# PEER experts: where the softmax, the last lookup and the token splits stand between route and experts

### Which function is being tuned?

```python
def peer_ffn(h, wq, subkeys, u_tab, v_tab):
    ...
        q = (xb @ wq).reshape(nt, P_HEADS, 2, P_QDIM // 2)
        s = jnp.einsum('thcd,hckd->thck', q, subkeys).astype(jnp.float32)
        s1, i1 = lax.top_k(s[:, :, 0], P_TOPK)
        s2, i2 = lax.top_k(s[:, :, 1], P_TOPK)
        cand_s = (s1[..., :, None] + s2[..., None, :]).reshape(nt, P_HEADS, P_TOPK * P_TOPK)
        cand_i = (i1[..., :, None] * P_NKEYS + i2[..., None, :]).reshape(nt, P_HEADS, P_TOPK * P_TOPK)
        top_s, pos = lax.top_k(cand_s, P_TOPK)
        idx = jnp.take_along_axis(cand_i, pos, axis=-1)
        gate = jax.nn.softmax(top_s, axis=-1).astype(xb.dtype)
        u = jnp.take(u_tab, idx, axis=0)
        act = jax.nn.gelu(jnp.einsum('thkd,td->thk', u, xb), approximate=False) * gate
        vv = jnp.take(v_tab, idx, axis=0)
        return jnp.einsum('thk,thkd->td', act, vv)
```

### What does the change do?

Softmax's maximum is subtracted before the last head's lookup. VectorE does the row half of that lookup itself, and GpSimd only the column half. ScalarE takes all of the copies of `h_nat`. `h_hi` is made of pieces of free buffers: five of its eight parts are in `gate` and are written during the route, three in `hT`; `h_lo` is written in place. The splits of the first expert tables stand ahead of the softmax's exponential. TensorE waits for each part of `h` by itself, runs two groups before the first `values`, and that one starts its sums with `start=True` instead of adding to banks filled with zeros. `acc` moves to `arena` and is zeroed after the first eight gathers are issued.

```diff
-        h_hi = rounded("h_hi", [P, KD, TD], "arena", 0)
-        h_lo = rounded("h_lo", [P, KD, TD], "hT", 0)
+        hT_r = rounded("hT_r", [P, KD, T], "hT", 0)
+        gate_r = rounded("gate_r", [P, 5, TD], "gate", 0)
+        h_lo = [hT_r[:, k, T0:T] for k in range(KD)]
+        h_hi = [gate_r[:, k, :] for k in range(5)] + [hT_r[:, 2 * k:2 * k + 2, 0:TD // 2] for k in range(3)]
+        def like(ap, k):
+            return ap if k < 5 else ap.rearrange("p (a n) -> p a n", a=2)
...
-        acc = gate[:, 0]
+        acc = arena[:, 0:NS * D].rearrange("p (s d) -> p s d", s=NS)
... TensorE, dense
+                            if first and j == 0:
+                                pe.wait_ge(sem["h_split"], KD * l + k + 1)
...
-                                              start=False, stop=(closes and j == GROUP - 1 and i == 2), skip_group_check=True)
+                                              start=(opens and j == 0 and i == 0),
+                                              stop=(closes and j == GROUP - 1 and i == 2), skip_group_check=True)
...
-                pe.wait_ge(sem["h_split"], KD * (l + 1))
-                experts(0, n0)
+                experts(0, n0, first=True)
+                experts(1, n0 + 1)
                 copied()
-                for out in outs_at:
-                    mm(out, const[0:1, C_SEL + P:C_SEL + 2 * P], const[0:1, 0:512], start=True, stop=False, skip_group_check=True)
-                with pe.Fori(0, NG // 2 - 1) as i:
+                values(0, n0, opens=True)
+                experts(0, n0 + 2)
+                values(1, n0 + 1)
+                with pe.Fori(0, NG // 2 - 2) as i:
... ScalarE, route
+            def leading(k):
+                do(R(h_hi[k]), like(hT[:, k, T0:T], k), ACT.Copy).then_inc(sem["h_led"], 1)
...
+                for k in range(5):
+                    leading(k)
+                first_tables(l)
+                do(sinks[:, 0:1], vecs[:, S_SINK:S_SINK + 1], ACT.Exp)
                 act.wait_ge(*me.due("gate_in"))
                 give(do(fin_v, fin_v, ACT.Exp), "gate_exp")
-                for half in range(2):
-                    copy_a(h_nat[:, 1, 512 * half:512 * half + 512])
+                for s in range(NS):
+                    for half in range(2):
+                        copy_a(h_nat[:, s, 512 * half:512 * half + 512])
... ScalarE, dense
+                for k in range(5, KD):
+                    leading(k)
                 for b in range(2):
                     act.wait_ge(sem[f"stage_out{b}"], 16 + 16 * (l + 1) * NB // 2)
-                for k in range(KD):
-                    do(R(h_hi[:, k, :]), hT[:, k, T0:T], ACT.Copy).then_inc(sem["h_led"], 1)
... GpSimd, lookups
-                    for w in range(2):
+                    kinds = (0, 1) if h + 1 < NH else (1,)
+                    for w in kinds:
... GpSimd, gathers
-                nc.gpsimd.memset(acc, 0.0).then_inc(sem["acc_zero"], 1)
...
+                        if step == GATHERS:
+                            nc.gpsimd.memset(acc, 0.0).then_inc(sem["acc_zero"], 1)
... VectorE, route
+                        if h + 1 == NH:
+                            link(V.tensor_copy(sums40, fv3[:, :, 0]))
+                            give(tt(fv3, fv3, bc(sums40, TOPK, 2), ALU.subtract), "gate_in")
...
+                            give(tt(*by_col), "places_ready")
+                            link(tt(*by_row))
+                            link(tt(hot[h % 2][:, 0], hot[h % 2][:, 0], bc(steps_, TOPK, 2), ALU.mult))
+                            link(V.tensor_reduce(pick3[:, 0, :, TOPK * h:TOPK * (h + 1)], hot[h % 2][:, 0], AX.X, ALU.add))
...
-                dve.wait_ge(sem["looked_up"], (l + 1) * NH)
-                link(V.tensor_copy(sums40, fv3[:, :, 0]))
-                give(tt(fv3, fv3, bc(sums40, TOPK, 2), ALU.subtract), "gate_in")
                 dve.wait_ge(*me.due("gate_exp"))
                 link(V.tensor_reduce(sums40, fv3, AX.X, ALU.add))
                 link(V.reciprocal(sums40, sums40))
+                dve.wait_ge(sem["looked_up"], (l + 1) * NH)
```

More of the change, by code:

```diff
@@ L800, in route @@
                     last.then_inc(sem["d_full"], 1)
-                for half in range(2):
-                    for s, opened, full in ((0, open_d, "d_full"), (1, open_a, "a_full")):
-                        out = opened()
+                for s in range(NS):
+                    for half in range(2):
+                        out = open_a()
                         for k in range(4):
                             last = tr(out[:, P * k:P * (k + 1)], hT[:, 4 * half + k, P * s:P * (s + 1)], ident)
-                        last.then_inc(sem[full], 1)
+                        last.then_inc(sem["a_full"], 1)
                 mark(("nat", l))
@@ L823, in dense, with experts @@
             def dense(l):
-                def experts(b, n):
+                def experts(b, n, first=False):
                     pe.wait_ge(sem["u_split"], n)
@@ L828, in experts, with values @@
                         pe.wait_ge(sem["gelu_done"], (n - 1) * GROUP + (j + 1))
+                        out = pair[:, j, 0:TD]
                         for k in range(KD):
+                            if first and j == 0:
+                                pe.wait_ge(sem["h_split"], KD * l + k + 1)
                             for i, (u, h) in enumerate(((u_hi, h_hi), (u_hi, h_lo), (u_lo, h_hi))):
-                                last = mm(pair[:, j, 0:TD], R(u[b][:, P * (KD * j + k):P * (KD * j + k + 1)]), R(h[:, k, :]),
-                                          start=(k == 0 and i == 0), stop=(k == KD - 1 and i == 2))
+                                last = mm(like(out, k if h is h_hi else 0), R(u[b][:, P * (KD * j + k):P * (KD * j + k + 1)]),
+                                          R(h[k]), start=(k == 0 and i == 0), stop=(k == KD - 1 and i == 2))
                         last.then_inc(sem["h_full"], 1)
-                def values(b, n, closes=False):
+                def values(b, n, closes=False, opens=False):
                     pe.wait_ge(sem["v_split"], n)
@@ L850, in dense @@
                 pe.wait_ge(sem["g_free"], G_AHEAD + (l + 1) * TD // 4)
-                pe.wait_ge(sem["h_split"], KD * (l + 1))
-                experts(0, n0)
+                experts(0, n0, first=True)
+                experts(1, n0 + 1)
                 copied()
-                for out in outs_at:
-                    mm(out, const[0:1, C_SEL + P:C_SEL + 2 * P], const[0:1, 0:512], start=True, stop=False, skip_group_check=True)
-                with pe.Fori(0, NG // 2 - 1) as i:
[L857 to L860, removed]
+                values(0, n0, opens=True)
+                experts(0, n0 + 2)
+                values(1, n0 + 1)
+                with pe.Fori(0, NG // 2 - 2) as i:
+                    experts(1, i * 2 + (n0 + 3))
+                    values(0, i * 2 + (n0 + 2))
+                    experts(0, i * 2 + (n0 + 4))
+                    values(1, i * 2 + (n0 + 3))
                 experts(1, n0 + NG - 1)
@@ L1070, in route @@
                         act.dma_start(mod_rows[:, 512 * n:512 * n + 512], row).then_inc(sem[f"row_out{n % 2}"], 16)
+                if l == 0:
+                    for b in range(2):
+                        act.wait_ge(sem[f"row_out{b}"], 16 * 6)
+                for k in range(5):
+                    leading(k)
+                first_tables(l)
+                do(sinks[:, 0:1], vecs[:, S_SINK:S_SINK + 1], ACT.Exp)
                 act.wait_ge(*me.due("gate_in"))
                 give(do(fin_v, fin_v, ACT.Exp), "gate_exp")
-                for half in range(2):
-                    copy_a(h_nat[:, 1, 512 * half:512 * half + 512])
+                for s in range(NS):
+                    for half in range(2):
+                        copy_a(h_nat[:, s, 512 * half:512 * half + 512])
             def routing_matrix(l):
@@ L1172, in _ @@
                 route(l)
-                first_tables(l)
                 routing_matrix(l)
@@ L1299, in lookups @@
                 gt = nc.gpsimd.tensor_tensor
+                done = l * (6 * NH - 1)
                 for h in range(NH):
                     pool.wait_ge(sem["places_ready"], l * NH + h + 1)
-                    done = 6 * (l * NH + h)
                     values = (steps[h % 2], top_i5[:, :, h, 1, :])
-                    for w in range(2):
+                    kinds = (0, 1) if h + 1 < NH else (1,)
+                    lo, n = kinds[0], len(kinds)
+                    for w in kinds:
                         gt(hot[h % 2][:, w], hot[h % 2][:, w], bc(values[w], TOPK, 2), ALU.mult).then_inc(sem["hot_pass"], 1)
-                    src = hot[h % 2].rearrange("p w t k n -> p (w t k) n")
-                    for i, dst in enumerate(sums_of):
-                        pool.wait_ge(sem["hot_pass"], done + 2 + i)
+                        done += 1
+                    src = hot[h % 2][:, lo:2].rearrange("p w t k n -> p (w t k) n")
+                    for dst in sums_of:
```

(34 more changed lines are left out.)

### What does the profiler show before the change?

One profiled execution on the slowest core, in us unless ns is written; L12 is line 12 of the kernel. 1 busy time (PEld: TensorE's weight loads), 2 busy tenths in 40 slices (PEclk: granted clock), 3 DMA queues, 4 the chain that ended last, 5 costly groups with the idle time before them and its releaser, 6 DMA issues.

```text
span 4159.9 us, 51278 instructions
## 1 busy us (share of the span) xinstructions
PE 3653.0 (88%) x17523; PEld 2878.2 (69%) x17523; DVE 3155.3 (76%) x5979; ACT 1214.8 (29%) x1818; POOL 1938.5 (47%) x1349
## 2 busy tenths in 40 slices
PE   6985578896889999999997956895889999999997
PEld 3454255443778998889986535453778998889986
DVE  1036554576979999999998167298979999999998
ACT  1031131111733333333332133100733333333332
POOL 0000000134657767777775000034657777778775
PEclk8987689898989999999999966997989999999999
DMA  5410001342679999999997100111679999999997
GB/s 203 166 43 7 0 1 41 115 159 82 181 267 399 398 403 396 401 401 396 403 396 302 74 33 1 51 41 41 180 271 397 401 399 397 400 400 398 399 398 302
DMA packets 318724, 1013.09 MB, mean 244 GB/s; under 512 B 23351, under 2 KB 121655, under 8 KB 296089
## 3 DMA queue, kind: packets, MB, share of 16 engines
q0 software_dynamic: 149936, 546.03, 33.7%
q1 hardware_dynamic: 166882, 440.55, 28.0%
q10 hardware_dynamic: 1800, 25.24, 1.6%
HBM read 958.16 MB, written 53.56 MB: 243 GB/s over the span
## 4 chain that ended last, share of the span: by engine, by line
PE 74%; DVE 13%; issue 6%; POOL 4%; ACT 2%; DMA 1%; POOLq 0%; DVEq 0%; ACTq 0%
PE pair L831 26%; PE bank L843 17%; PE pair L843 8%; PE bank L448 6%; PE bank L780 4%; POOL arena L1283 4%; PE bank L767 3%; PE bank L367 1%; PE pair L555 1%; PE bank L629 1%; DVE arena L1687 1%; PE bank L592 1%; DVE arena L1807 1%; DVE hT L1461 1%; DMA x<-in_x 1%
## 5 line engine op out<-in xcount | busy, mean ns | idle before, releaser
L1329 POOL DMA_INDIRECT arena<-in_peer_v,picked x512 | 834.2, 1629 | 238.7 <-issue 124.6
L1329 POOL DMA_INDIRECT arena<-in_peer_u_rows,picked x512 | 758.5, 1482 | 353.1 <-DVE dots L1923 225.6
L831 PE MATMUL pair<-h_hi,u_hi 128*128 128x384 f32 x2048 | 689.3, 337 | 30.9 <-issue 30.9
L831 PE MATMUL pair<-h_hi,u_lo 128*128 128x384 f32 x2048 | 687.5, 336 | 0.0
L831 PE MATMUL pair<-h_lo,u_hi 128*128 128x384 f32 x2048 | 687.4, 336 | 0.0
L1943 DVE SCALAR_TENSOR_TENSOR gate<-arena,act,gate 128x1024 f32<-128x1024 f32 x512 | 640.9, 1279 | 6.7 <-DVE act L1935 6.6
L1923 DVE CUSTOM_DVE_ANT_0 arena<-arena 128x1024 f32<-128x1024 f32 x512 | 612.4, 1219 | 15.1 <-DVE dots L1929 15.1
L831 PEld LDWEIGHTS pair<-h_hi,u_hi 128*128 128x128 f32 x2048 | 387.5, 189 | 39.6 <-issue 33.9
L1106 ACT ACTIVATE u_hi<-ring 128x2048 fp32r<-128x2048 f32 x128 | 245.4, 1919 | 522.9 <-DMA ring<-in_peer_u 522.9
L831 PEld LDWEIGHTS pair<-h_lo,u_hi 128*128 128x128 f32 x2048 | 387.2, 189 | 6.4
L831 PEld LDWEIGHTS pair<-h_hi,u_lo 128*128 128x128 f32 x2048 | 386.9, 189 | 0.0
(11 more groups left out here) (301 smaller groups left out, 5845.2 us busy)
## 6 DMA issues: line engine op xcount, KB each, us to landing
ring<-in_peer_u SPq DMA_DIRECT2D x128, 1024.0 KB, 8.0
ring<-in_peer_v SPq DMA_DIRECT2D x128, 1024.0 KB, 9.3
routing<-arena SPq DMA_DIRECT2D x24, 2048.0 KB, 8.7
arena<-routing SPq DMA_DIRECT2D x64, 768.0 KB, 9.9
ring<-in_w_ada SPq DMA_DIRECT2D x12, 2048.0 KB, 10.5
ring<-in_w_ada ACTq DMA_DIRECT2D x12, 2048.0 KB, 7.7
ring<-in_peer_wq SPq DMA_DIRECT2D x8, 2048.0 KB, 7.8
ring<-in_w_in SPq DMA_DIRECT2D x6, 2048.0 KB, 12.7
```

Source lines behind the costliest of these rows:

```text
L831: last = mm(pair[:, j, 0:TD], R(u[b][:, P * (KD * j + k):P * (KD * j + k + 1)]), R(h[:, k, :]), start=(k == 0 and i == 0), stop=(k == KD - ...
L1329: pool.indirect_dma_start(gathered[:, b, :], None, rows, bass.IndirectOffsetOnAxis(picked[:, n:n + 1], 0)).then_inc(sem[f"row_in{b}"], 16)
```

### How fast was the old version?

| | before |
|---|---|
| median of 3 runs | 4166.13 us (4164.41 to 4169.88) |
| the profiled execution: own time, span | 4161.74 us, 4159.9 us |
| granted TensorE clock, mean | 0.925 |
| busy: TensorE, VectorE, ScalarE, GpSimd | 88%, 76%, 29%, 47% |
| chain that ended last: TensorE, VectorE, GpSimd, issue | 74%, 13%, 4%, 6% |
| zero fill of the banks (line 855) in the chain, layer 0 | 5.67 us |
| readback of a part of the routing matrix, issue to landing | 9.9 us (median) |

### What was predicted before the run?

GpSimd's chain was taken to bound layer 0's tail, the routing readback and VectorE the first values. Gains of 4 (tail, layer 0), 10 (tail, layer 1) and 34 (entry) sum to 48 us: 4166 to 4118, 8 in 10 between 4100 and 4140.

### Did it help?

The kernel now needs 1.7% less time.

The kernel after the change takes 4095.09 us (median; 4091.72 to 4101.48), before it 4165.27 us; the ratio is 0.983, with a 95% interval of 0.982 to 0.985.

What follows compares the result with a forecast made beforehand.

Steps and rivals of the forecast that it cites:

- 34 and 14 us: Forecast gains over both layers: 34 us at the experts' entry (17 a layer); at the route's tail 4 plus 10 us.
- the column loads in layer 0: Route's tail, layer 0: GpSimd's column loads still follow the lookup, so only GpSimd being free some 4 us earlier counts.
- Softmax and the last lookup: Route's tail: halved lookup takes about 5 us instead of 8.9; in layer 1 softmax and table splits leave the chain, 10 us.
- The entry's start: Experts' entry: TensorE, idle 15.47 us and starting at 1180.94, can start near 1167, just behind the last eviction.
- what sets the first values: Experts' entry: first values wait for the routing readback, some 10 us, and VectorE: near 1191 to 1193 instead of 1209.
- The zero fill: Experts' entry: TensorE spends about 5.5 us filling banks with zeros after its first group; afterwards two groups run without it.
- The rival: TensorE's clock falls, or steady groups lose the lead and two-part operands run slower: about 4180 us; chance of slower 0.03.

### Why was the prediction right in direction and too small?

The main cause of the 70 us is time taken off the one chain of work that leads from the end of the route (its tail) into the first groups of the experts (their entry): 44 us at the experts' entry and 25.5 us at the route's tail, summed over the two layers, with the steady groups unchanged to 0.1 us. With the old tail and the new entry the kernel took 4117.87 us, about 48 us under before; the tail gives the rest. The forecast had 34 and 14 us; two of its steps failed.

**The first step that failed: the column loads in layer 0.** The prediction let only GpSimd's earlier end of the lookup count there, 4 us, since GpSimd's loads of the modulation's columns follow the lookups. The tail gained 13.3 us. The loads were issued by 1039.8 us; the 6 us behind them, which the chain of the kernel before calls issue, were GpSimd's wait for VectorE, on the way from softmax through the transposes, with ScalarE's three table splits at the end of the same way. The timeline of the kernel before:

```profile
1044.28 3.71 ACT L1106 ACTIVATE u_hi<-ring 128x2048 fp32r<-128x2048 f32 x2
...
1045.88 0.82 POOL L1283 TENSOR_TENSOR arena<-arena 128x384 f32<-128x384 f32 x1 [6.10 <-DVE arena L1891]
...
1047.89 1.89 ACT L1111 ACTIVATE v_hi<-ring 128x2048 fp32r<-128x2048 f32 x1
...
1049.69 0.97 ACT L1090 ACTIVATE arena<-arena 128x128 f32<-128x128 f32 x3
```

The first routing product starts at 1050.21, behind ScalarE's first scaling (line 1090): it needs one scaling of ScalarE's and one product of GpSimd's, and the latter had ended by 1046.7. With the loads put behind the routing matrix in the kernel before, the first routing product came 33.13 us after the last top 16, just as without the edit. With the table splits alone put back behind the softmax, the whole change lost 6.5 us in layer 0 and 5.8 in layer 1: they counted in both. Between the two traces of layer 0, the lookup's end comes 2.4 us earlier after the last top 16, softmax behind it takes 4.6 us less (1.28 of them the exponential's table load, which now runs ahead), the way from the transposes to the first routing product 4.8 less, and the routing matrix 1.5 less. The shares of softmax and lookup are read from the traces; no run tested either by itself. This step, 4 us counted where 13.3 were gained, is 9 of the 22 us that were missing.

**Softmax and the last lookup.** In layer 1 the prediction took 10 us for tail and splits; it was 12.2, of which 5.8 are the splits. Softmax left the chain as forecast. The lookup shared between VectorE and GpSimd gave less than the 4 us forecast. It ran from 1021.80 to 1032.03 us before, 10.2 us where the prediction had read 8.9, and from 1021.20 to 1029.30 after, 8.1 us and not 5, as the two engines slowed each other down (below).

**The entry's start: right.** TensorE was to start just behind the last eviction of the routing matrix; it does, 0.06 us behind it (1152.56 against 1152.50), and has been idle for 0.69 us instead of 15.47. With the splits of `h` all put back behind the store of the routing matrix, the entry became 6.1 and 10.5 us longer.

**The second step that failed: what sets the first values.** The first `values` were to wait for the readback of the routing matrix, some 10 us on its way, and for VectorE's work behind it, with 17 us gained a layer. The readback released VectorE after 4.5 us. In layer 0 of the kernel before it had landed after 4.9 us; the 9.9 us are the median of all 64 readbacks, nearly all of them in the steady groups. VectorE was done at 1171.73, and TensorE's second group, behind the store and gelu, ended 3.2 us after that and came last. With the zero fill alone put back behind the two groups, the entry grew by 5.7 and 5.8 us, all that the fill takes: TensorE had no time left there. In layer 0, 10.14 us of the store, 1.28 of gelu's table load and 10.18 of the group make up most of the new entry of 24.11 us; in layer 1 the store took 8.65 and the group 8.56, and the entry is 21.00 us. The table load's 1.28 us is 1283 ns in the Trainium skill (ScalarE: Activation LUTs, What ACT_TABLE_LOAD costs), and the trace agrees; the drain of 1380 ns that the page adds doesn't show here, where gelu starts 0.01 us after the load. The entry gained 20.7 and 23.4 us, over both layers 10 more than forecast.

**The zero fill: mis-sized.** Taken at 5.5 us, the products that filled the six banks with zeros were worth 8.5 (a part of the entry's gain, not one beside it): put back alone, they added 5.7 us of their own and 2.75 us to the products behind them, at half the clock. The kernel before shows the same fall:

```profile
1192.20:1197.80 5.60, 5.60 (x13) 2.14 (x12) 4.84 (x5) 2.16 (x4) 0.00 (x0) 0.94 0.52 187
1197.80:1203.00 5.20, 5.20 (x17) 5.13 (x17) 4.08 (x6) 1.17 (x1) 1.23 (x2) 0.50 0.33 101
```

These are windows of layer 0 (granted clock in the third column from the right), the fill and then the second group, which took 11.34 us where a steady one takes 8.33. In layer 1 the fill took 7.16 us and the group 9.94.

**The rival: it didn't come.** In it, VectorE and the gathers lose the lead in the steady groups, or the two-part operands run slower. The steady groups take 1056.8 us before and after (TensorE is busy through all 960 us from 1240 to 2200 in both, at a granted clock of 1.00), and the products with parts of `h` in two pieces take 334 to 336 ns like all others.

### What carries over to other kernels?

- A wait shown as issue behind an engine's work is not work of that engine: look at what released its next instruction, and follow every engine that has a part in the first job of the next stage. Here ScalarE's 5.6 us of preparation, which could be done long before, stood right ahead of that job, beside a chain that got the attention.
- Where a store and a readback lie between two stages, put into the gap whatever needs neither: here a whole group of the experts fits under the store. The steady groups, though VectorE is busy for 914 of 960 us in them, passed the lead on in full.
- Price small odd products (a zero fill by one row) with what they do to the products behind them.

### What did the runs show of the hardware?

**The granted clock after the fill.** TensorE counts as busy through all 5.60 us of the zero fill (products of one row, 1 x 128 by 1 x 512), at a granted clock of 0.94, and then gets 0.50, which is 1.2 GHz of 2.4, for about 5 us; in the kernel before with the second group, and with the fill put back with the first values. After the wait of 15.47 us it was 0.51 too. Behind the wait of 2.10 us in layer 0 of the kernel after it was 0.97 for 1.5 us and then 0.55 for 3.7 us, in a group that took 10.18 us; behind the 0.56 us of wait in layer 1 it was 1.00, and the group took 8.56 us. The Trainium skill (TensorE: Matmul & The Clock Gate, Part 1: The HAM clock gate) has the low clock as the default that activity releases; the wait agrees with it, the fall behind a stretch in which the engine is shown busy doesn't follow from it, and here the measurement decides. What in the fill lets the clock fall, no run shows; the ends of products are modelled in the profile, so its busy time doesn't exclude short idle times inside the fill.

**VectorE and GpSimd on the shared lookup.** Timeline of the kernel after, the last lookup of layer 0:

```profile
1021.15 1.49 DVE L1891 TENSOR_TENSOR arena<-arena,const 128x1280 bf16<-128x1280 f32 x1
1021.20 3.91 POOL L1330 TENSOR_TENSOR arena<-arena 128x1280 bf16<-128x1280 bf16 x1 [16.29 <-DVE arena L1890]
1022.68 3.78 DVE L1892 TENSOR_TENSOR arena<-arena 128x1280 bf16<-128x1280 bf16 x1
1025.19 3.71 POOL L1336 TENSOR_TENSOR arena<-arena 128x640 bf16<-128x640 bf16 x3
```

GpSimd's product takes 3.91 us here and 2.62 in the other lookups; its first sum of 640 takes 2.38 us, against 1.25 for a sum of that size before. They look as if taken in turn: GpSimd's product ends 2.5 us after VectorE's comparison, VectorE's product 1.35 us after GpSimd's, GpSimd's sum 1.1 us after VectorE's. The Trainium skill (SBUF — State Buffer, Who interferes with whom) says that a VectorE instruction with two SBUF inputs contends with a GpSimd one that reads SBUF; the trace agrees. So half of the work on the second engine saved 2.1 us of 10.2, not half.
